# Running token sums gathered and scattered with the rows of a mixture of experts, in place of a closing stage

### What does this kernel compute?

```python
g_sel = jnp.argmax(lg, axis=-1)
top_w, top_i = lax.top_k(pe, TOP_K)
top_w = top_w / jnp.sum(top_w, axis=-1, keepdims=True)
gate = top_w * jnp.take_along_axis(pg, g_sel[:, None], axis=1)
eid = g_sel[:, None] * EXPERTS_PER_GROUP + top_i
...
    return (jax.nn.silu(xb @ w_gate[e]) * (xb @ w_up[e])) @ w_down[e]
...
x = x + gt2 * moe
return rmsnorm(x, g_final)
```

### What does the change do?

The residual stream is stored to DRAM beside the normed rows, so that a row of `token_rows` holds, for each quarter of the width, 256 elements of the normed row and 256 of the running sum. A gather brings both (2 KB pieces instead of 1 KB). VectorE multiplies the product by the token's gate (listed by expert with small matmuls) and by the gate of the layer, adds it to the gathered sum, and GpSimd scatters the sum back. Each expert also norms its sums and scatters them to the output; the row is left out (its index is out of bounds) where the token still has a second expert to come. The experts go through the groups in turn (0, 8, 16, 24, 1, ...), so that a sum is back in DRAM before its token is gathered again. `finish` is gone, five row buffers take the place of two, and the last of the eight slots moves into the arena.

```diff
+EXPERT = [(n % NG) * EPG + n // NG for n in range(NE)]
...
-                    act.dma_start(a.h_rows[n * P:(n + 1) * P, :], xrow[n % 2][:]).then_inc(h_out[n % 2], 16)
+                    act.dma_start(a.rows[n * P:(n + 1) * P, :, 0, :], xrow[n % 2].rearrange("p (g d) -> p g d", g=GROUPS)).then_inc(h_out[n % 2], 16)
+
+                def store_sum(n):
+                    act.dma_start(a.rows[n * P:(n + 1) * P, :, 1, :], s.x1[:, n, :].rearrange("p (g d) -> p g d", g=GROUPS)).then_inc(r_out, 16)
...
-    slices = a.h_rows.rearrange("n (g d) -> (n g) d", g=GROUPS)
-    pool.indirect_dma_start(s.xg[n % 2][:, b * SLICE:(b + 1) * SLICE], None, slices, bass.IndirectOffsetOnAxis(ap=s.token[:, b, n:n + 1], axis=0),
-                            bounds_check=GROUPS * N - 1, oob_is_err=False).then_inc(s.gathered[n % 2], 16)
+    slices, e = a.rows.rearrange("n g w d -> (n g) (w d)"), EXPERT[n]
+    pool.indirect_dma_start(s.xg[n % ROWS][:, b * 2 * SLICE:(b + 1) * 2 * SLICE], None, slices, bass.IndirectOffsetOnAxis(ap=s.token[:, b, e:e + 1], axis=0),
+                            bounds_check=GROUPS * N - 1, oob_is_err=False).then_inc(s.gathered[n % ROWS], 16)
...
+            def gather_rows(n):
+                pool.wait_ge(sums_sent[(n - NG) % ROWS], sent(n - NG))
...
+                for b in range(BLOCKS):
+                    gather(pool, a, s, n, b)
+
+            def scatter_sums(n):
+                for b in range(BLOCKS):
+                    pool.wait_ge(sum_ok, BLOCKS * n + b + 1)
+                    pool.indirect_dma_start(sum_slices, bass.IndirectOffsetOnAxis(ap=s.row[:, b, EXPERT[n]:EXPERT[n] + 1], axis=0),
+                                            x.parts(n)[1][:, b, :], None, bounds_check=2 * GROUPS * N - 1,
+                                            oob_is_err=False).then_inc(sums_sent[n % ROWS], 16)
+
+            def scatter_rows(n):
+                for b in range(BLOCKS):
+                    pool.wait_ge(row_ok, BLOCKS * n + b + 1)
+                    at = b * NE + EXPERT[n]
+                    pool.indirect_dma_start(out_slices, bass.IndirectOffsetOnAxis(ap=s.last_row[:, at:at + 1], axis=0),
+                                            x.parts(n)[0][:, b, :], None, bounds_check=GROUPS * N - 1,
+                                            oob_is_err=False).then_inc(rows_sent[n % ROWS], 16)
...
             for n in range(NE):
-                if n + 2 < NE:
-                    pool.wait_ge(x_turned, n + 1)
-                    gather(pool, a, s, n + 2, 0)
+                if n >= 2:
+                    scatter_rows(n - 2)
+                if n >= 2 and n + 2 < NE:
+                    gather_rows(n + 2)
...
                 if n >= 1:
-                    scatter(n - 1)
-            scatter(NE - 1)
+                    scatter_sums(n - 1)
+            scatter_rows(NE - 2)
+            scatter_rows(NE - 1)
+            scatter_sums(NE - 1)
...
-                    dve.tensor_tensor(x.y[n % 2][:, b * SLICE:(b + 1) * SLICE], sums[:, b, :], x.gate2_slices[:], ALU.mult).then_inc(y_ok, 1)
+                    stt(y[:, b, :], sums[:, b, :], x.gate[:, b, e:e + 1], x.gate2_slices[:], ALU.mult, ALU.mult).then_inc(y_ok, 1)
+                    dve.wait_ge(y_ok, BLOCKS * n + b + 1)
+                    tt(total[:, b, :], total[:, b, :], y[:, b, :], ALU.add).then_inc(sum_ok, 1)
+
+            def finish_rows(n):
+                y, total = x.parts(n)
+                dve.wait_ge(squared, BLOCKS * (n + 1))
+                for g in range(GROUPS):
+                    move = dve.tensor_copy(x.corner[:, g, :], x.squares[quad(g), n % 2, :])
+                c.step(move)
+                c.step(dve.tensor_reduce(x.mean[:], x.corner[:].rearrange("p g b -> p b g"), AX.X, ALU.add))
+                ts(x.mean[:], x.mean[:], EPS, None, ALU.add).then_inc(mean_ok, 1)
+                dve.wait_ge(rooted, n + 1)
+                c.step(dve.reciprocal(x.inverse[:], x.root[:]))
...
+                for b in range(BLOCKS):
+                    stt(y[:, b, :], total[:, b, :], x.rstd[:, b:b + 1], x.gain_slices[:], ALU.mult, ALU.mult).then_inc(row_ok, 1)
...
                 if n + 1 < NE:
                     turn_x(n + 1)
+                if n >= 2:
+                    finish_rows(n - 2)
                 hidden(n)
                 if n >= 1:
-                    move_y(n - 1)
+                    add_rows(n - 1)
...
-            stay_awake(pe, x.p_hl[:, 0, :], s.ident[:], AWAKE_END)
...
-            last.tensor(pe)
```

More of the change, by code:

```diff
@@ L57 @@
 SLOTS = 8
+ROWS = 5
 WHALVES = 3
@@ L1929, in __init__ @@
         self.slots += [s.ahead[:, w, :] for w in range(2)]
-        self.slots += [t.sb(f"slot{i}", [P, 2 * CHUNK])[:] for i in range(len(self.slots), SLOTS)]
-        self.xg, self.y, self.silu, self.h = s.xg, s.y5, s.silu5, s.h5
+        self.slots += [t.sb(f"slot{i}", [P, 2 * CHUNK])[:] for i in range(len(self.slots), SLOTS - 1)] + [s.last_slot]
+        self.xg, self.silu, self.h = s.xg, s.silu5, s.h5
         self.xt = [t.sb(f"xt{b}", [P, KD, BLOCKS, QUAD]) for b in range(2)]
@@ L1945, in __init__, with parts @@
         self.over_work = t.sb("over_work", [P, D])
-        self.gate2, self.gate2_slices = t.sb("gate2_rows", [P, D]), t.sb("gate2_slices", [P, SLICE])
+        self.gate2_slices, self.gain_slices = t.sb("gate2_slices", [P, SLICE]), t.sb("gain_slices", [P, SLICE])
+        self.gate_code = s.arena[:, 8 * 512:10 * 512].bitcast(BF16)[:, 0:2 * NT * 3 * NE].rearrange("p (u d e) -> p u d e", u=2 * NT, d=3)
+        self.gate_match = s.arena[:, 12 * 512:14 * 512].bitcast(BF16).rearrange("p (u q) -> p u q", u=2 * NT)
+        self.gate_part, self.gate_rest = t.sb("gate_part", [P, 3, 2 * NT], BF16), t.sb("gate_rest", [P, 2, 2 * NT])
+        self.gate_listed, self.gate_sum = t.sb("gate_listed", [P, NE]), t.sb("gate_sum", [P, NE])
+        self.gate = s.h5[:, BLOCKS * ES:BLOCKS * ES + BLOCKS * NE].rearrange("p (b e) -> p b e", b=BLOCKS)
+        self.junk = t.sb("junk5", [P, SLICE], BF16)
+        self.squares, self.corner = t.sb("squares5", [P, 2, BLOCKS]), t.sb("corner5", [QUAD, GROUPS, BLOCKS])
+        self.mean, self.inverse, self.term, self.root = (t.sb(n, [QUAD, BLOCKS]) for n in ("mean5", "inverse5", "term5", "root5"))
+        self.scrap = t.sb("scrap5", [P, 1])
+        self.rstd = t.sb("rstd5", [P, BLOCKS])
+    def parts(self, n):
+        both = self.xg[n % ROWS].rearrange("p (b w d) -> p w b d", b=BLOCKS, w=2)
+        return both[:, 0], both[:, 1]
 class OverTables:
@@ L2096, in experts, with sent, uses, main_experts @@
         q = ExpertSems(t, s)
-        main_experts(nc, a, s, x, q, spare_blocks(t, a, s, x, q), finish(t, a, s, x, q))
-def main_experts(nc, a, s, x, q, spare, last):
-    loaded, used, gathered, scattered = q.loaded, q.used, q.gathered, q.scattered
+        main_experts(nc, a, s, x, q, spare_blocks(t, a, s, x, q))
+def sent(n):
+    return 16 * BLOCKS * (n // ROWS + 1)
+def uses(slot):
+    return len(range(slot, len(part_order()[0]), SLOTS))
+def main_experts(nc, a, s, x, q, spare):
+    loaded, used, gathered, sums_sent, rows_sent = q.loaded, q.used, q.gathered, q.sums_sent, q.rows_sent
     x_turned, silu_ok, h_ok, h_turned, y_made, y_ok = q.x_turned, q.silu_ok, q.h_ok, q.h_turned, q.y_made, q.y_ok
+    sum_ok, squared, row_ok = q.sum_ok, q.squared, q.row_ok
+    mean_ok, rooted = q.mean_ok, q.rooted
     c_in, over_ready, over_listed = s.const_in, q.over_ready, q.over_listed
@@ L2135, in _ @@
[L2135 to L2141, removed]
+                        cols = slice(g * SLICE, (g + 1) * SLICE)
@@ L2150, in scatter @@
-            def scatter(n):
-                for b in range(BLOCKS):
[L2153 to L2156, removed]
+            sum_slices = a.rows.rearrange("n g w d -> (n g w) d")
@@ L2158, in _ @@
             steps = Counter(pool, over_ready)
-            for b in range(BLOCKS):
-                gather(pool, a, s, 1, b)
+            for n in range(1, NG):
+                for b in range(BLOCKS):
+                    gather(pool, a, s, n, b)
             for n in range(NE):
-                if n + 2 < NE:
-                    pool.wait_ge(x_turned, n + 1)
-                    gather(pool, a, s, n + 2, 0)
+                if n >= 2:
+                    scatter_rows(n - 2)
+                if n >= 2 and n + 2 < NE:
+                    gather_rows(n + 2)
@@ L2181, in _, with squares, root @@
                     over.places(pool, steps, 1)
[L2182 to L2187, removed]
-                if n >= 1:
-                    scatter(n - 1)
-            scatter(NE - 1)
-            pool.wait_ge(over_ready, over.STEPS + 2)
+                if n >= 1:
+                    scatter_sums(n - 1)
+            scatter_rows(NE - 2)
+            scatter_rows(NE - 1)
+            scatter_sums(NE - 1)
+            pool.wait_ge(over_ready, over.STEPS)
             count = spare.count(pool)
-            for b in range(2):
-                pool.wait_ge(scattered[b], 16 * BLOCKS * (NE // 2))
```

(164 more changed lines are left out.)

251 lines of the change are left out of this document (73 added, 178 removed).

### What does the profiler show before the change?

One profiled execution on the slowest core, in us unless ns is written; L12 is line 12 of the kernel. 1 busy time (PEld: TensorE's weight loads), 2 busy tenths in 40 slices (PEclk: granted clock), 3 DMA queues, 4 the chain that ended last, 5 costly groups with the idle time before them and its releaser, 6 DMA issues.

```text
span 1215.4 us, 31373 instructions
## 1 busy us (share of the span) xinstructions
PE 1158.6 (95%) x13824; PEld 930.6 (77%) x13824; DVE 557.6 (46%) x1052; ACT 279.2 (23%) x561; POOL 261.8 (22%) x330
## 2 busy tenths in 40 slices
PE   4799999999999999999988999999999999999986
PEld 1799988888888888788876788787788788676642
DVE  1765554343287888866684222222222222222217
ACT  3842211121265666632220000000000000000004
POOL 0000000000210000000003543544535435433220
PEclk9899999999999999999998999999999999999998
DMA  9639854444377778371059999999999999999958
GB/s 378 272 143 314 284 189 134 154 136 149 99 253 238 171 175 152 102 227 61 36 206 368 414 413 415 413 414 414 413 411 412 415 412 412 410 412 411 407 195 332
DMA packets 96156, 345.31 MB, mean 284 GB/s; under 512 B 18564, under 2 KB 47092, under 8 KB 68372
## 3 DMA queue, kind: packets, MB, share of 16 engines
q1 hardware_dynamic: 75107, 312.04, 67.9%
q10 hardware_dynamic: 11696, 14.44, 4.0%
q0 software_dynamic: 9216, 16.82, 3.7%
HBM read 310.18 MB, written 35.14 MB: 284 GB/s over the span
## 4 chain that ended last, share of the span: by engine, by line
PE 43%; DMA 6%; SPq 4%; DVE 3%; issue 1%; POOL 0%; DVEq 0%; POOLq 0%
PE p_layers L2278 22%; PE p_layers L2293 11%; SPq L2062 4%; DMA ahead<-in_w_down 3%; PE p_y L2085 3%; DMA slot<-in_w_up 2%; PE p_y L2087 2%; PE p_y L2086 2%; DVE x L2547 1%; PE p_turn L1814 1%; PE p_turn L1824 1%; DMA y_rows<-arena 1%; DMA raw<-y_rows 0%; DVE x L2535 0%; PE p_y L296 0%
## 5 line engine op out<-in xcount | busy, mean ns | idle before, releaser
L1908 POOL DMA_INDIRECT arena<-h_rows,arena x96 | 98.9, 1030 | 168.8 <-PE p_layers L2278 138.2
L2278 PE MATMUL p_layers<-slot,xt 128*32 128x256 f32 x2208 | 129.8, 380 | 1.6 <-DMA slot<-in_w_up 1.3
L2204 ACT ACTIVATE arena<-p_layers 128x384 f32<-128x384 f32 x32 | 15.7, 491 | 498.0 <-PE p_layers L2278 498.0
L2226 DVE TENSOR_TENSOR arena<-arena,p_layers 128x384 f32<-128x384 f32 x32 | 17.7, 554 | 238.9 <-ACT arena L2204 238.9
L2154 POOL DMA_INDIRECT y_rows<-arena x96 | 95.7, 997 | 131.1 <-DVE arena L2243 115.3
L2278 PEld LDWEIGHTS p_layers<-slot,xt 128*32 128x32 f32 x2208 | 98.8, 110 | 29.0 <-issue 7.3
L2085 PE MATMUL p_a<-tokens_high,half_high 128*128 128x512 f32 (+1 forms) x272 | 102.0, 375 | 0.7 <-DVE half_low L705 0.6
L2086 PE MATMUL p_a<-tokens_low,half_high 128*128 128x512 f32 (+1 forms) x272 | 100.9, 371 | 0.0
L2087 PE MATMUL p_a<-tokens_high,half_low 128*128 128x512 f32 (+1 forms) x272 | 100.8, 370 | 0.0
L2278 PE MATMUL p_layers<-raw,xt 128*32 128x256 f32 x1632 | 97.1, 380 | 0.8 <-issue 0.3
L2243 DVE TENSOR_TENSOR arena<-p_layers,gate_slices 128x256 f32<-128x256 f32 x96 | 40.6, 423 | 108.3 <-PE p_layers L2293 97.4
(11 more groups left out here) (393 smaller groups left out, 2217.8 us busy)
## 6 DMA issues: line engine op xcount, KB each, us to landing
slot<-in_w_down SPq DMA_DIRECT2D x26, 1024.0 KB
raw<-in_w_ada SPq DMA_DIRECT2D x24, 1024.0 KB, 8.0
slot<-in_w_gate SPq DMA_DIRECT2D x23, 1024.0 KB
slot<-in_w_up SPq DMA_DIRECT2D x23, 1024.0 KB
raw<-in_w_gate SPq DMA_DIRECT2D x17, 1024.0 KB
raw<-in_w_up SPq DMA_DIRECT2D x17, 1024.0 KB
ahead<-in_w_gate SPq DMA_DIRECT2D x16, 1024.0 KB
ahead<-in_w_up SPq DMA_DIRECT2D x16, 1024.0 KB
```

The source lines that it names most:

```text
L1908: pool.indirect_dma_start(s.xg[n % 2][:, b * SLICE:(b + 1) * SLICE], None, slices, bass.IndirectOffsetOnAxis(ap=s.token[:, b, n:n + 1], ax ...
L2278: last = pe.matmul(gate_up[quad(g), b, :, :], x.xt[n % 2][:, k, b, :], weights[:, :, r, g * ES:(g + 1) * ES], start=(k == 0), stop=(k == K ...
```

### What were the times without the change?

| | |
|---|---|
| median of 3 runs | 1216.27 us (1213.99 to 1217.55) |
| span of the profiled execution | 1215.4 us |
| PE busy | 1158.6 us (95%) |
| VectorE busy | 557.6 us (46%) |
| ScalarE busy | 279.2 us (23%) |
| GpSimd busy | 261.8 us (22%) |
| moved by DMA | 345.31 MB, mean 284 GB/s |
| end of the last expert's matmuls | about 1178 us |

### What happened to the run time?

New time over old: 1.0741, so slower.

The changed kernel takes 1305.53 us (median of 4 runs, 1303.47 to 1309.14) against 1216.07 us before (1213.99 to 1217.55): a ratio of 1.0741, with an interval of 1.072 to 1.0761, or 89 us more. The forecast was 1226 us, 1212 to 1240.

The account below looks back on a forecast made before the run. The prediction took the expert stage as bounded by TensorE and a saturated DMA stream at once. 1216.3 us plus 28 for added bytes minus 18 for the shorter ending gave 1226 us, between 1212 and 1240.

Parts of the forecast that it names:

- tight, but the gathers run two experts ahead: Expert stage, GpSimd: nine indirect issues per expert instead of six take some 13 us of 16.3 us, with gathers issued early.
- The bytes: Expert stage: 12.6 MB added to a saturated stream come out at the stage's end, taken as 28 us more.
- the forecast's two rates: Price of the added 12.6 MB: 30.5 us at 413 GB/s, 34 us at the indirect queue's 374 GB/s.
- The ending: After the last product: 37.4 us replaced by 18 to 20 us, giving back about 18 us.
- 8 were forecast: In the ending: one expert's sum, squares, root and scaling, some 18 small steps with waits, about 8 us.
- 6 were forecast: In the ending: six indirect issues of about 1 us each instead of three.
- a landing of at most 6.45: At the end of the kernel: the last scattered rows land in DRAM within at most 6.45 us.

### Why was the prediction right in its direction and wrong in its size?

The forecast was 1226 us: 28 us more for added bytes in a saturated stage, 18 us less for a shorter ending. The kernel took 1305.5 us.

**The step that failed** was that GpSimd's nine indirect issues per expert, some 13 us of TensorE's 16.3, were "tight, but the gathers run two experts ahead". That counted the issues and left out what stands between them. The gathers did not run two experts ahead. The gather for expert n+2 stood in GpSimd's order behind the output scatter of expert n-2, which waits for a norm that VectorE does only after the transpose for expert n+1: one ring of transpose, norm, three scatters, three gathers and a landing, 18.2 and 21.8 us in two successive turns, 18.9 us on average. And the gather has to wait until the sums of the expert four places earlier have landed in DRAM, which are the last thing GpSimd has issued before it: a second ring of nine issues (11.6 us, less than the 13 allowed for) and a landing (5.7 us). With the gather moved ahead of the output scatter it took 17.3 us in one turn, 16.2 to 18.9 in others, and 21 to 25 in the seven in which GpSimd also makes tables for tokens beyond an expert's 96. Both rings are above the 15.7 us that an expert took before.

**These two rings are the main cause of the 89 us**, and they have to be taken out together for it to show. With the gather issued ahead of the output scatter the kernel took 1290.6 us; with the old order and the sums scattered to another tensor, so that no gather waits for their landing, 1304.2 us (this leaves the first expert's product out of a token's sum); with both, 1231.8 us. The bytes and the number of issues are the same in all of them. With the gather first and no output scatters at all, which shortens the second ring by three issues and leaves the landing in it, it took 1226.6 us.

Where the time went is read from the end of the last expert's matmuls in the profiled executions. The rows are of the kernel before, of the changed one and of the one with both rings open:

```profile
1172.62 5.39 PE L2293 MATMUL p_layers<-slot,ht 128*32 128x256 f32 x96 [1.48 <-issue]
```

```profile
1275.70 2.37 PE L2436 MATMUL p_layers<-arena,ht 128*32 128x256 f32 x40
```

```profile
1202.12 5.39 PE L2435 MATMUL p_layers<-arena,ht 128*32 128x256 f32 x96 [0.65 <-issue]
```

They end at 1178.0, 1278.1 and 1207.5 us. So the rings cost 70.6 us (1278.1 - 1207.5), and the rest of the change costs the stage 29.5 us (1207.5 - 1178.0). The ending went from 37.4 us to 23.6 us (1301.7 - 1278.1), 13.8 us less. 70.6 + 29.5 - 13.8 = 86.3 us, the difference of the two spans, 1301.7 and 1215.4.

How the 70.6 us divide can be read from the windows of the changed kernel and of the one with both rings open, from 664 us, about where the first expert's matmuls begin, to the end of the last expert's (us, busy us and instructions of PE, PEld, DVE, ACT and POOL, granted clock, DMA share, GB/s):

```profile
664.00:1278.10 614.10, 532.66 (x9256) 341.58 (x9248) 276.78 (x812) 150.59 (x340) 304.94 (x362) 0.93 0.89 348
```

```profile
664.00:1207.50 543.50, 508.91 (x9256) 355.02 (x9256) 290.44 (x816) 153.75 (x340) 308.22 (x362) 0.99 0.98 393
```

TensorE stood idle for 81.4 us against 34.6, 46.8 us more, and the same 9256 matmuls took 532.7 us against 508.9, 23.8 us more, at a mean granted clock of 0.93 against 0.99. So about two thirds of what the rings cost is waiting, and one third comes with the lower clock.

**The bytes** were forecast at 28 us, somewhat below the 30.5 and 34 us that the forecast's two rates gave. Copies of 11.8 MB that nobody reads, put into the kernel before, cost 28.1 us. The mechanism and the price of a megabyte hold: the eight slots hide nothing of what is added to a stream with a share of 1.02. The stage with both rings open ended 29.5 us later, but it is not shown that this is the bytes alone. By count of rows 12.6 MB were added, while the profile gives the indirect queue only 8.45 MB more (25.27 against 16.82). And the first expert of that kernel starts 10.7 us later (first transpose at 663.3 us against 652.6), for which the forecast had no term. An estimate from these, 8.45 MB at 413 GB/s (20.5 us) and the later start, is 31.2 us and fits about as well, so the nearness of 28 to 29.5 may be luck.

**The ending** was forecast to leave 18 to 20 us and left 23.6; the gain was 13.8 us, not 18. From the last product it took 8.5 us to the first output scatter (8 were forecast), then 7.4 us for six issues (6 were forecast), and 7.7 us from the end of the last issue to the end of the execution, where a landing of at most 6.45 was forecast:

```profile
1286.61 0.97 POOL L2213 DMA_INDIRECT out<-x,arena  x1 [3.95 <-DVE x L2368]
1287.88 0.97 POOL L2213 DMA_INDIRECT out<-x,arena  x1 [0.30 <-issue]
1289.16 0.97 POOL L2213 DMA_INDIRECT out<-x,arena  x1 [0.30 <-issue]
1290.44 0.97 POOL L2204 DMA_INDIRECT token_rows<-x,arena  x1 [0.30 <-issue]
1291.72 0.98 POOL L2204 DMA_INDIRECT token_rows<-x,arena  x1 [0.30 <-issue]
1293.00 0.97 POOL L2204 DMA_INDIRECT token_rows<-x,arena  x1 [0.30 <-issue]
```

Three of the six scatter sums that no expert reads any more. They landed 2.1 us after their issue, the last at about 1295.1 us, and from 1296 us on the DMA share is 0.00 and no engine is busy. So the last 6.6 us are not a landing, and what they are stays open.

**Even without the rings** the change loses: 1231.8 us against 1215.3. What it adds to a full stream (29.5 us) is more than the closing stage gives back (13.8 us).

GpSimd's order and its waits stand in the diff and could have been written out ahead of the run. The busy shares don't show them: GpSimd is busy 27% of the span in the changed kernel and VectorE 52%.

### What carries over to other kernels?

When a gather reads what an earlier scatter wrote, write down the ring: the work of the issuing engine between the two, in its own order, plus the landing. If the scatter is the last thing issued before the gather that needs it, each turn pays the whole landing. The five row buffers did not help here, because the wait is for data and not for a buffer. An engine's issue order is a dependency like a semaphore: an early gather behind a scatter that waits for late work is a late gather. And where two rings are of nearly the same length, undoing either alone shows little (15 and 1 us here), and both together most of the loss (74 of 89 us).

### What did the runs show of the hardware that was not expected?

An indirect scatter shows 0.97 us on GpSimd, but the next issue follows it after 1.27 to 1.33 us. In the kernel with the gather moved ahead of the output scatter, the landing of the sums was seen only 5.7 us after the last of three had ended, with a DMA share of 1.01 over these 5.7 us. The Trainium skill, "Perfetto Trace Analysis", section "Summary: the profiler window per engine type", says that the window of a DMA issued by GpSimd covers writing its descriptors and hides the data movement; the 0.97 us beside 5.7 us agree. "DMA: Bandwidth & Descriptors" of the Trainium skill, section "Anatomy of one DMA — SWDGE (gpsimd) path", puts the fixed part of such a DMA at about 2.0 us, mostly the wait for the receipt of the write. The last three scatters of sums in the changed kernel, issued with a DMA share of 0.03 or less, landed 2.1 us after their issue, in agreement. But the median of all 96 was 6.5 us, and it was the longer time that closed the second ring. The two cases differ in how busy the DMA engines were; no run changed that alone.

Idle turns also cost clock. In the changed kernel TensorE stood idle for 5.96 us before 903.68 us, and the next 96 matmuls took 7.97 us instead of 5.37. The windows of the idle stretch, of these matmuls and of the ones behind them (same columns as above):

```profile
897.30:903.60 6.30, 0.42 (x8) 0.00 (x0) 4.35 (x19) 3.35 (x5) 0.47 (x1) 0.88 1.00 416
903.70:911.60 7.90, 7.90 (x100) 4.56 (x104) 3.23 (x7) 1.53 (x6) 6.07 (x7) 0.67 0.56 193
911.60:922.00 10.40, 10.40 (x200) 6.50 (x192) 7.04 (x22) 3.35 (x5) 4.11 (x5) 1.00 0.92 347
```

A mean granted clock of 0.67 over 7.9 us is a mixture of the two levels, 1.2 and 2.4 GHz; behind it the clock is at 2.4 GHz again. This comes after the wait and is no cause of it: with both rings open the clock was 1.00 between 700 and 800 us.
